# Scores one projection later, a multiplied mask and a division on ScalarE in a decoder layer's last attention group

**Trace summary.** The page is one execution under the profiler, slowest core; times in us unless marked ns, Lnnn a source line. Parts: engine busy times, 40 slices in busy tenths (PEclk is TensorE's granted clock), DMA queues, the critical chain, the costliest instruction groups (busy, mean ns, idle before and its releaser), DMA issues.

```text
span 1465.6 us, 26303 instructions; the slowest of 8 cores (1457.6 to 1465.6 us)
## 1 busy us (share of the span) xinstructions
PE 1410.4 (96%) x7308; PEld 704.2 (48%) x7308; DVE 671.7 (46%) x1043; ACT 629.8 (43%) x2170; POOL 737.3 (50%) x753
## 2 busy tenths in 40 slices
PE   4999999999999899899999999999999999999998
PEld 1445554556665455444444444444444444444443
DVE  3646787565666677666323333302302302302554
ACT  4844444467777788677322222231031031033222
POOL 3747777767767677676312212363063063065454
PEclk9999999999999999999999999999999999999999
DMA  9994465936556988989951221779033033002444
GB/s 258 221 185 98 87 123 123 136 81 122 124 110 128 165 173 160 173 156 161 153 126 49 46 66 43 131 128 144 0 58 58 1 58 58 1 15 39 124 120 123
DMA packets 239485, 158.44 MB, mean 108 GB/s; under 512 B 159600, under 2 KB 217072, under 8 KB 239344
## 3 DMA queue, kind: packets, MB, share of 16 engines
q1 hardware_dynamic: 194800, 108.88, 32.3%
q0 software_dynamic: 44544, 47.88, 24.0%
HBM read 148.09 MB, written 19.14 MB: 114 GB/s over the span
## 4 chain that ended last, share of the span: by engine, by line
PE 84%; DMA 4%; DVE 3%; ACT 3%; issue 3%; POOL 2%; SPq 1%; ACTq 0%; DVEq 0%; POOLq 0%
PE pz L941 48%; PE ps L941 24%; PE pt L941 3%; DMA sb_qT<-sb_qkf 2%; PE po L941 2%; ACT sb_E L1463 1%; POOL sb_kf L1809 1%; DMA sb_wk<-w_in 1%; PE ps L1148 1%; PE po L1168 1%; DVE sb_qkf L1625 1%; ACT pz L1433 1%; DVE sb_tA L1612 1%; PE po L1169 1%; PE po L1010 0%
## 5 line engine op out<-in xcount | busy, mean ns | idle before, releaser
L941 PE MATMUL pz<-sb_wb,sb_hT_own 128*128 128x512 bf16 x1384 | 319.4, 379 | 2.4 <-ACT sb_v L1392 1.4
L1778 POOL TENSOR_TENSOR sb_aT<-sb_rl 128x512 bf16<-128x512 f32 x128 | 133.6, 1046 | 242.9 <-ACT sb_rl L1343 242.7
L941 PE MATMUL ps<-sb_wdn,sb_aT 128*128 128x512 bf16 x1024 | 223.6, 379 | 0.0
L941 PE MATMUL pz<-sb_actT,sb_wu 128*128 128x512 bf16 x1024 | 221.8, 379 | 0.9 <-ACT sb_rl L1343 0.9
L1343 ACT ACTIVATE sb_rl<-pz 128x512 f32<-128x512 f32 x128 | 76.4, 597 | 312.4 <-PE pz L941 308.3
L941 PEld LDWEIGHTS pz<-sb_wb,sb_hT_own 128*128 128x128 bf16 x1384 | 149.0, 111 | 128.2 <-issue 4.3
L1702 DVE TENSOR_TENSOR sb_x_t<-ps,sb_x_t 128x512 f32<-128x512 f32 x64 | 44.3, 692 | 264.1 <-PE ps L941 264.1
L941 PEld LDWEIGHTS pz<-sb_actT,sb_wu 128*128 128x128 bf16 x1024 | 100.1, 98 | 121.9 <-issue 1.3
L941 PEld LDWEIGHTS ps<-sb_wdn,sb_aT 128*128 128x128 bf16 x1024 | 100.2, 98 | 120.8
L1899 POOL TENSOR_TENSOR sb_qkf<-sb_tA,sb_tB 128x512 bf16<-128x512 f32 x69 | 98.1, 1422 | 74.6 <-DVE sb_tB L1614 71.5
L1463 ACT ACTIVATE sb_E<-ps,sb_rsK 128x128 bf16<-128x128 f32 x384 | 104.5, 383 | 40.8 <-PE ps L1148 40.8
(11 more groups left out here) (220 smaller groups left out, 2163.4 us busy)
## 6 DMA issues: line engine op xcount, KB each, us to landing
sb_tab<-atabs SPq DMA_DIRECT2D x69, 128.0 KB, 3.9
scr_att<-sb_ut SPq DMA_DIRECT2D x32, 264.0 KB, 3.2
sb_wb<-w_in POOLq DMA_DIRECT2D x8, 1024.0 KB, 22.1
sb_xt<-x_own SPq DMA_DIRECT2D x16, 512.0 KB, 3.9
sb_wu<-w_up POOLq DMA_DIRECT2D x8, 1024.0 KB, 15.2
sb_wdn<-w_down POOLq DMA_DIRECT2D x8, 1024.0 KB, 19.6
y<-sb_ot SPq DMA_DIRECT2D x15, 512.0 KB, 3.0
sb_wb<-w_in POOLq DMA_DIRECT2D x24, 256.0 KB, 5.0
```

The lines of the kernel that those rows point to most:

```text
L941: ins = pe.matmul(out, l, r, start=(i == 0), stop=(i == n - 1))
L1778: pool.tensor_tensor(out=k.aT[:, j, tg * 512:(tg + 1) * 512], in0=k.rl1[u % 2][:], in1=k.rl1[u % 2][:], op=ALU.mult).then_inc(k.e_aT, 1)
```

**Starting point.**

| what | value |
|---|---|
| median of 3 runs | 1467.01 us (1464.98 to 1470.31) |
| profiled execution | 1466.67 us, span 1465.6 us on its slowest core |
| spans of the cores | 1457.6 to 1465.6 us, granted clock 0.997 to 0.999 |
| TensorE busy | 1410.4 us, 96% of the span |
| VectorE, ScalarE, GpSimd busy | 671.7, 629.8, 737.3 us |
| 550 to 590 us: TensorE, VectorE, ScalarE, GpSimd busy, DMA share | 38.23, 30.18, 32.85, 28.19 us, 0.89 |
| 630 to 670 us, the same | 38.52, 27.37, 30.46, 27.20 us, 0.95 |
| VectorE's 16 divisions in the last group | 13.1 us, 821 ns each |

**Reference program.**

```python
GROUPS = (window, dilation) = (128, 1), (512, 4), (2048, 16)     # 4 heads of 128 each
h = rmsnorm(x, g_mix); z = h @ w_in
y = retention_chunkwise(rq, rk, rv); ret_branch = (silu(rg) * rmsnorm(y)) @ w_ret_out
aq, ak = rotate(rmsnorm(aq)), rotate(rmsnorm(ak))
for g, (window, dilation) in enumerate(GROUPS):                   # banded blocks of 128 queries, 256 keys
    s = einsum(q, [k_prev, k_own]) * 128 ** -0.5
    s = where(valid, s, -inf); e = exp(s - max)
    outs[g] = einsum(e / sum(e), v); lses[g] = max + log(sum(e))
o = sum_g softmax(lses)[g] * outs[g]                              # groups merged by denominators
x = x + (sig(g_A) * ret_branch + sig(g_B) * (o @ w_att_out)) @ w_o
x = x + square(relu(rmsnorm(x) @ w_up)) @ w_down
x = x + sig(rmsnorm(x) @ w_pg) * (p @ w_pp)
```

**Patch.** The scores' place in the order moves back by 1.8 us (LAG 9.4 to 11.2), except for the last two steps. In the last group the identity matmuls and their additive mask are gone, VectorE multiplies the exponentials by the 0/1 mask as in the other groups, the V product is placed a further projection later, VectorE keeps the reciprocal alone, and ScalarE multiplies each head by it (`ob_mul`, four activations).

```diff
 ATT_SCALE = 128.0 ** -0.5
 GROUPS = ((2, 16), (1, 4), (0, 1))
 NT2 = 2 * NT
-LAG = 9.4
+LAG = 11.2
 LAG_DT = 5.0
 STEP_OWN = 6.9
 STEP_PRE = 3.9
...
                         ev += [(at + 3.6, "zq", m)]
                         ev += self.item(n, e)
                         n += 1
-                        s = e + (LAG + 1.6 if q < 3 * NT - 1 else 7.0)
-                        ev += [(s, "S", q), (s + 0.5, "ex", q), (s + (4.5 if g else 3.4), "U", q), (s + (5.1 if g else 4.0), "ut", q)]
-                        if g:
-                            ev += [(s + 1.8, "mk", q)]
-                        if q == 2 * NT - 3:
-                            ev += [(s + 3.0, "am", 0)]
+                        s = e + (LAG + 1.6 if q < 3 * NT - 2 else 11.0 if q < 3 * NT - 1 else 7.0)
+                        w = 1.9 if g == 0 and q < 3 * NT - 1 else 0.0
+                        ev += [(s, "S", q), (s + 0.5, "ex", q), (s + 4.5 + w, "U", q), (s + 5.1 + w, "ut", q), (s + 1.8, "mk", q)]
                         if g == 1:
                             ev += [(s - 5.0, "ut_in", q)]
                         if g == 0:
-                            ev += [(s - (14.0 if j == 0 else 7.5), "mg_in", j), (s + 4.5, "ob", j), (s + 7.6, "ob_st", j)]
+                            ev += [(s - (14.0 if j == 0 else 7.5 if j == 1 else 4.5), "mg_in", j), (s + 5.6 + w, "ob", j), (s + 6.3 + 1.2 * w, "ob_mul", j),
+                               (s + 8.3 + 1.2 * w, "ob_st", j)]
                             if 8 <= j < 12:
                                 ev += [(at + 1.75 + LAG_DT + 0.01, "oT_part", j - 8)]
                         q += 1
...
             for pr in range(2):
                 if i >= 1:
                     pe.wait_ge(k.b_E, 2 * (i - 1) + pr + 1)
-                added = i >= 2 * NT
-                if added:
-
-                    if i == 2 * NT:
-                        pe.wait_ge(k.c_am, 2)
-                    am = k.am[:, 256:512] if i == 2 * NT else k.am[:, 0:256]
-                    pe.matmul(k.ps[pr][:], k.ident[:], am.unsqueeze(1).to_broadcast([128, 2, 256]), start=True, stop=False)
                 for hh in range(2):
                     h = 2 * pr + hh
                     for kk in range(2):
                         c0 = (hh * 2 + kk) * 128
                         ins = pe.matmul(k.ps[pr][:, c0:c0 + 128], k.kst[(m - 1 + kk) % KR][:, h * 128:(h + 1) * 128],
-                                        k.qT[i % 3][:, h * 128:(h + 1) * 128], start=not added, stop=not added or c0 == 384)
+                                        k.qT[i % 3][:, h * 128:(h + 1) * 128], start=True, stop=True)
                 ins.then_inc(k.b_S, 1)
         if what == "U":
             m = step_of(i)
...
                 pe.wait_ge(k.c_memset, 4)
                 pe.wait_ge(k.r_rb, 4 * NT)
             for pr in range(2):
-                if i < 2 * NT:
-                    pe.wait_ge(k.b_P, i + 1)
-                else:
-                    pe.wait_ge(k.b_E, 2 * i + pr + 1)
+                pe.wait_ge(k.b_P, i + 1)
                 if i >= 1:
                     pe.wait_ge(k.b_ut, 2 * (i - 1) + pr + 1)
                 for hh in range(2):
...
             if i >= VR:
                 act.wait_ge(k.b_U, 2 * ATT.reader(i - VR) + 2)
             act.copy(out=k.vaug[i % VR][:, :, 0:128], in_=hv(k.zb[V_BANK[i]], 4, 128)).then_inc(k.b_vc, 1)
+        if what == "ob_mul":
+            act.wait_ge(k.m_rl, i + 1)
+            if i >= 2:
+                act.wait_ge(k.m_out[i % 2], 16 * (i // 2))
+            u = hv(k.mg[i % 2][:], 4, 132)
+            for h in range(4):
+                ins = act.activation(out=k.ob[i % 2][:, h * 128:(h + 1) * 128], in_=u[:, h, 0:128], func=AF.Copy,
+                                     scale=k.rl[i % 2][:, h:h + 1])
+            ins.then_inc(k.m_ob, 1)
         if what == "ex":
             if i == 0:
                 act.wait_ge(k.r_o, 2 * NT)
...
         if what == "ob":
             u = hv(k.mg[i % 2][:], 4, 132)
             dve.wait_ge(k.b_ut, 2 * (2 * NT + i) + 2)
+            if i >= 2:
+                dve.wait_ge(k.m_ob, i - 1)
             dve.reciprocal(out=k.rl[i % 2][:].unsqueeze(2), in_=u[:, :, 128:129]).then_inc(k.m_rl, 1)
-            dve.wait_ge(k.m_rl, i + 1)
-            if i >= 2:
-                dve.wait_ge(k.m_out[i % 2], 16 * (i // 2))
-            dve.tensor_tensor(out=hv(k.ob[i % 2][:], 4, 128), in0=u[:, :, 0:128],
-                              in1=k.rl[i % 2][:].unsqueeze(2).to_broadcast([128, 4, 128]), op=ALU.mult).then_inc(k.m_ob, 1)
         if what == "bz":
             for which in range(2):
                 n = 2 * i + which
...
             c = i % 4 * 2
             w, c0, sem = ((k.wK, 4608, k.w_k), (k.wQ, 3072, k.w_q), (k.wV, 6144, k.w_v))[i // 4]
             load(w[2][:, c:c + 2, :], colw(k.w_in, c0, 512)[:, c:c + 2, :], sem[0])
-        if what == "am":
-
-            pool.wait_ge(k.c_pool, 32)
-            for w, mask in enumerate((k.msk, k.mskf)):
-                pool.tensor_scalar(out=k.am[:, w * 256:(w + 1) * 256], in0=mask[:], scalar1=-1.0, scalar2=1e30,
-                                   op0=ALU.add, op1=ALU.mult).then_inc(k.c_am, 1)
         if what == "w_part":
             pool.wait_ge(k.b_z, ATT_LAST_Z[1] + 1)
             pool.wait_ge(k.b_v, ATT_LAST_V[1] + 1)
```

More of the change, by code:

```diff
@@ L547, in tiles @@
         self.gs = tile("gs", [128, 3, 512], F32)
-        self.at -= 1024
-        self.am = tile("am", [128, 512], BF16)
         self.tab = ring("tab", [128, 256], F32, 3)
@@ L658, in sems @@
         self.c_gain = s("c_gain")
-        self.c_am = s("c_am")
         self.c_bg = s("c_bg")
```

**Estimate beforehand.** TensorE was taken as the limit where the change acts, then ScalarE in the last group's steps. Gains of 5 + 3 - 0.5 = 7.5 us gave 1459.5 us, with a range of 1453.5 to 1467.

**After the run.** Slower: a run takes 1.5% more time than it did.

The changed kernel takes 1487.46 us (median of 6 runs, the fastest 1485.42) against 1465.8 us before (6 runs). The ratio is 1.0147 with a 95% interval of 1.0122 to 1.0171: slower by some 21.5 us, where 7.5 us faster was forecast. Ratios here leave out executions in which one half of the cores ran at a lower clock, as one of these six did (1704.12 us). The profiled execution took 1488.59 us; its span (from the first to the last instruction of a core) is 1487.5 us on core 0 and 1476.5 to 1487.5 us over the cores.

What follows compares the result with a forecast made beforehand.

Steps and rivals of the forecast that it cites:

- help elsewhere: Outside the last group: projections ahead of the later scores cover part of their 10.7 us of waits for transposed queries, 3 us won.
- 6.6 to 6.7 us, 5 us won: Last group: ScalarE becomes the limit at 6.6 to 6.7 us a step against 6.91, 5 us won over sixteen steps.
- 6.05 us a step: Last group: TensorE's step without the additive masks and the pause for ScalarE's exponentials, down from 6.91 us.
- stays below the step: Last group: VectorE gives up the division (0.82 us), takes a mask product (0.77 us) and, from 27.37 of 40 us, sets no limit.
- 0.5 us: Last attention step: a mask product now ahead of its V product, 0.8 us, mostly behind gate projections, costs 0.5 us.
- The strongest way to the other side, 1470 us: Last group: ScalarE and VectorE hold each other up, projection banks release late, steps take 7.2 us, 5 us lost in sixteen.
- 2 us won by the later scores: In the 1470 us case: gain from the waits for transposed queries, set against the 5 us lost.

**Why the prediction was wrong.**

The main cause of the loss is the part of the change that was forecast to help: the scores' later place. It alone, in the kernel before, made it slower by a ratio of 1.0102, and the median span over the cores went from 1460.2 to 1478.3 us; with the whole change it is 1482.3 us. Its largest single cost, 10.4 us, is in the first group, where ScalarE's squares of the next keys now stand ahead of the exponentials that TensorE waits for. The rest (mask on VectorE, later V product, division on ScalarE), without the later scores, also costs: a ratio of 1.0083 and 1473.7 us. The two do not add up. By stages, in medians over eight cores, the first attention group went from 157.8 to 168.2 us, the last from 102.4 to 109.1 us, and what lies behind the last scores from 764.8 to 771.7 us; the second group won 3.6 us. In the first group and behind the last scores it is the order of work on the in-order engines that costs; the last group is explained only in part. With the first group's scores alone put back to their old place the ratio was 1.0072 instead of 1.0147, and with two late V products alone put one projection earlier it was 1.0080.

**The later scores "help elsewhere", 3 us won: this step failed most.** It counted only what later scores can win, their waits for transposed queries. They do win in the second group (3.6 us). It put at nothing what the new place does to ScalarE's order. In the first group the four squares of the next keys now come ahead of the exponentials, these start 1.30 us after the scores instead of 0.60, TensorE stands before each product with V, and each of sixteen steps takes 10.45 us instead of 9.7: 10.4 us lost in a group where TensorE had been without a matmul for 1.0 to 4.8 us. With the later scores alone, and no new work in the last group, the first group lost the same 10.4 us; with its scores alone put back, and the rest as changed, it took 160.9 us, of which 1.7 us is where its end is marked.

**The last group's step "6.6 to 6.7 us, 5 us won": this step failed too.** It took TensorE's own work for 6.05 us a step and added up ScalarE's busy time to 6.6 to 6.7 us as the new limit. The first sum was good, the second was no limit: single steps took 6.1 us. But the steps did not stay so, and the group went from 102.4 to 109.1 us. Two things are seen in the trace. First, the query's norm came late from ScalarE, and VectorE's scaling by it, 0.68 us before, was then held behind GpSimd's products, 2.10 us on average on one core and up to 3.24 us; the queries were late, and scores waited. Moving the division by 2.2 us in ScalarE's order, with no change of any engine's work, brought the scaling back to 0.68 us and the group to 105.1 us, most of it in the first five steps (31.2 us instead of 35.0); the kernel as a whole was not measurably faster (1486.76 and 1487.93 us). Second, the loss against the kernel before lies in the last three steps, 24.7 us instead of 18.2, while the first twelve took 84.5 against 84.1. There the last two transpositions of queries are issued at most 0.8 us behind weight loads and land after 5.5 to 7.7 us instead of 2.4 to 5.9, and the clock spends 10.2 us at its lower level (median). Moving the division left these three at 23.2 us. No run moved the weight loads, so why they cost that much stays open. Nor is it additive: later scores alone gave 109.1 us for the group, the rest of the change alone 116.3 us, both together 109.1 us, neither 102.4 us.

**VectorE "stays below the step": wrong as an argument.** It was busy 71.02 of 84 us on one core of the changed kernel, of which 23.1 us was the held scaling (11 times, against 12 times and 8.1 us before). The sum had no term for one engine's instruction being held by another's.

**The last step's mask product, "0.5 us": mis-sized, and the wrong term.** The mask product was no trouble. The later V product of the third last step put its division behind the last exponentials, so the last merged rows were asked for 5.4 us after the last scores and landed at 726.0 us, VectorE waited 8.57 us for them, and the gates behind it made TensorE wait 5.06 us on that core. It cost 6.9 us, and only with both halves of the change (764.7 us behind the last scores with the later scores alone, 764.6 us with the rest alone, 771.7 us with both); with the V products of the third and second last steps one projection earlier it was gone (764.7 us).

**The strongest way to the other side, 1470 us,** had ScalarE and VectorE holding each other up in the last group, 5 us lost. That group did lose 6.7 us, but mostly in other steps and in part for other reasons, and the way had nothing for the two other places, so it gave a seventh of the loss. It also still counted 2 us won by the later scores.

**The clock had no term.** Every core spent 13.6 to 27.3 us at the lower level between 550 and 760 us, where before one core had 3.4 us, after stretches in which TensorE had waited. A matmul of a projection starts 0.43 us after the one before it at this level and 0.22 us at the upper (in the first case weight loads at 709.03, 709.46 and 709.88 us on core 0), so this costs at most half of that time, 6.8 to 13.6 us a core, and less where TensorE would have waited anyway. It goes with the spread in the last group: three cores with 10.2 us at the lower level took 106.6 to 108.3 us, the five with 13.7 to 20.5 us took 109.1 to 112.3 us. It is a part of the sums above, not one beside them, and no part of the first group's 10.4 us, where no core left the upper level. With the later scores alone one core kept the upper level through the last group and still took 107.5 us, 5 us above the median before; so the fallen clock enlarges that loss and does not make it alone. It was not measured by itself.

**What to carry to other kernels.**

When one event of an in-order schedule moves, read anew, engine by engine and for every stage that shares the rule, what it now stands ahead of and behind; a sum of busy times says nothing of that. Cut the trace at one instruction that all kernels have and compare stage by stage before believing in one cause. A resource that is released by a moved instruction (here the merge buffer) has to be followed to the transfer it starts, above all at the end of a stage.

**What the runs showed of the hardware.**

A VectorE product with both inputs in SBUF (128x512, f32 to bf16) took 0.68 us when it began 0.27 us ahead of a GpSimd product, and 3.23 us in a case where it began 0.17 us ahead by the trace: it then ended 0.57 us after the second of two GpSimd products of 1.28 and 1.26 us. The lead does not tell by itself. Over all traces here, 329 such products that began 0.24 to 0.4 us ahead were never held; of those that began less than 0.24 us ahead, 40 of 53 were held in the changed kernel and none of 40 in the kernel before. VectorE's products that read one input from PSUM took 0.67 to 0.69 us all the while in the last group. With GpSimd's table product cut to 8 columns the mean of the held product fell from 2.1 us (core 5 of the changed kernel) to 1.2 us (core 1).

The Trainium skill, "SBUF — State Buffer", section "Who interferes with whom", says that a VectorE instruction with two SBUF inputs contends with a GpSimd instruction that reads SBUF, and that the one that comes second waits. The trace agrees on which are held: products with two SBUF inputs, not those with one. Which came first cannot be read from the starts in the trace, as the 3.23 us case shows, and the hold here went on over two GpSimd instructions, not one.
